# A mixture-of-experts block: scatters that add into one array, and a down bias taken out of the expert loop

**Trace summary.** How to read it: one execution, slowest core, us unless ns; L and a number is a source line. 1 busy time by engine, 2 the same in 40 slices (tenths; PEclk the granted TensorE clock), 3 DMA queues, 4 the chain that set the end, 5 groups by cost and what they waited for, 6 DMA issues and landing times.

```text
span 1626.8 us, 19736 instructions
## 1 busy us (share of the span) xinstructions
PE 1510.0 (93%) x6872; PEld 1067.3 (66%) x6872; DVE 1234.4 (76%) x879; ACT 1025.1 (63%) x789; POOL 362.6 (22%) x326
## 2 busy tenths in 40 slices
PE   6997899975799999999999999999999999999962
PEld 5876677853566666666666666666666666666641
DVE  5479846446488888888888888888888788888886
ACT  4244663234477777777777777777777777777741
POOL 2140000027122222213222212222222222222132
PEclk9999999997899999999999999999999999999976
DMA  7216412645599999999999999999999999999954
GB/s 237 104 53 254 160 52 105 257 174 200 184 357 371 367 368 355 358 373 364 362 370 368 365 366 358 358 372 366 362 366 368 371 367 357 361 369 362 343 218 168
DMA packets 104896, 487.57 MB, mean 300 GB/s; under 512 B 14288, under 2 KB 14800, under 8 KB 71520
## 3 DMA queue, kind: packets, MB, share of 16 engines
q1 hardware_dynamic: 95104, 461.56, 74.6%
q0 software_dynamic: 9760, 25.60, 4.8%
HBM read 457.43 MB, written 29.69 MB: 299 GB/s over the span
## 4 chain that ended last, share of the span: by engine, by line
PE 84%; DVE 5%; issue 3%; POOL 3%; ACT 3%; DMA 1%; SPq 0%; POOLq 0%; ACTq 0%; PEldq 0%; DVEq 0%
PE ps L1396 26%; PE ps L1398 25%; PE ps L1397 25%; PE ps L1633 2%; POOL table_dram L716 2%; PE ps L1618 1%; PE ps L1626 1%; PE ps L1650 1%; DVE score L1092 1%; DVE top L1090 1%; DVE score L1074 1%; PE ps L1480 1%; POOL raw L752 1%; ACT whi L799 1%; DVE wlo L1017 1%
## 5 line engine op out<-in xcount | busy, mean ns | idle before, releaser
L1256 DVE TENSOR_TENSOR lo<-raw,hi 128x2048 fp32r<-128x2048 f32 x384 | 883.2, 2313 | 221.9 <-ACT hi L913 221.9
L913 ACT ACTIVATE hi<-raw 128x2048 fp32r<-128x2048 f32 x384 | 735.4, 1915 | 264.6 <-PE ps L1398 264.6
L1396 PE MATMUL ps<-hi,xeh 128*96 128x512 f32 x1024 | 408.9, 399 | 0.0
L1398 PE MATMUL ps<-hi,xel 128*96 128x512 f32 x1024 | 403.7, 394 | 0.0
L1397 PE MATMUL ps<-lo,xeh 128*96 128x512 f32 x1024 | 403.5, 394 | 0.0
L1396 PEld LDWEIGHTS ps<-hi,xeh 128*96 128x96 f32 x1024 | 166.2, 162 | 80.3 <-issue 13.0
L1398 PEld LDWEIGHTS ps<-hi,xel 128*96 128x96 f32 x1024 | 166.2, 162 | 72.1
L1397 PEld LDWEIGHTS ps<-lo,xeh 128*96 128x96 f32 x1024 | 166.5, 163 | 67.3
L1396 PE MATMUL ps<-hi,aTh 128*96 128x512 f32 x512 | 206.4, 403 | 0.0
L1398 PE MATMUL ps<-hi,aTl 128*96 128x512 f32 x512 | 201.9, 394 | 0.0
L1397 PE MATMUL ps<-lo,aTh 128*96 128x512 f32 x512 | 201.6, 394 | 0.0
(11 more groups left out here) (217 smaller groups left out, 1442.0 us busy)
## 6 DMA issues: line engine op xcount, KB each, us to landing
raw<-in_w_gate_up_dram SPq DMA_DIRECT2D x256, 1024.0 KB, 6.5
raw<-in_w_down_dram SPq DMA_DIRECT2D x128, 1024.0 KB, 6.5
wraw<-in_w_in_dram SPq DMA_DIRECT2D x7, 2048.0 KB, 8.6
y_dram<-zeros SPq DMA_DIRECT2D x4, 2048.0 KB, 21.0
raw<-y_dram SPq DMA_DIRECT2D x4, 2048.0 KB, 8.7
late_dram<-zeros SPq DMA_DIRECT2D x2, 2048.0 KB, 24.3
wraw<-in_w_out_dram SPq DMA_DIRECT2D x2, 2048.0 KB, 8.6
gates<-in_x_dram SPq DMA_DIRECT2D x4, 512.0 KB, 5.1
```

Of the source, the lines that this page charges most:

```text
L913: s.activation(hi[:, half_of(off), :], raw[:, slot_of(off), :], ACT.Copy).then_inc(ehi_done, 1)
L1256: v_.tensor_tensor(lo[:, half_of(off), :], raw[:, slot_of(off), :], hi[:, half_of(off), :].bitcast(F32), ALU.subtract).then_inc(elo_done, 1)
L1396: m_(o, ah, bh, start=start, stop=False)
L1398: return m_(o, al, bh, start=False, stop=stop)
```

**Old kernel.**

- time, median of 3 runs: 1632.85 us (1631.03 to 1633.6)
- profiled execution: its own time: 1628.36 us
- profiled execution: span: 1626.8 us
- TensorE busy: 1510.0 us, 93% of the span
- VectorE busy: 1234.4 us, 76%
- ScalarE busy: 1025.1 us, 63%
- GpSimd busy: 362.6 us, 22%
- mean granted TensorE clock: 0.968

**Task.**

```python
def expert_ffn(h, w_router, b_router, w_gate_up, b_gate_up, w_down, b_down):
    logits = xt @ w_router + b_router
    top_val, top_idx = lax.top_k(logits, EXPERT_TOP_K)
    gate = jax.nn.softmax(top_val, axis=-1)
    ...
    def expert_block(args):
        xb, e = args
        gu = xb @ w_gate_up[e] + b_gate_up[e]
        g, u = gu[:, 0::2], gu[:, 1::2]
        g = jnp.minimum(g, SWIGLU_LIMIT)
        u = jnp.clip(u, -SWIGLU_LIMIT, SWIGLU_LIMIT)
        act = (u + 1.0) * (g * jax.nn.sigmoid(SWIGLU_ALPHA * g))
        return act @ w_down[e] + b_down[e]
    ys = lax.map(expert_block, (xs, blk_e))
    out = jax.ops.segment_sum(ys * row_g[:, None], row_tok, num_segments=T)
...
x = x + expert_ffn(h2, ...)
return rmsnorm(x, norm_final)
```

**Modification.** The expert outputs are scattered with an add into one array, `acc_dram`, which first gets the residual `X`. The down bias of all experts is one product of the tokens' gates (512 x 32, with high and low parts in 96 rows) with `b_down`, added to `X` during the first expert; the loop has no down bias product. The up bias lies in 128 rows, columns 0 to 1023 in rows 0 to 63 and the others in rows 64 to 127, and its four products alternate between the halves. The first gather of expert 1 is issued after six of the sixteen table scatters. Clearing `y_dram` and the late arrays, loading them back and summing them is gone; `acc_dram` is loaded into `X` at the end.

```diff
             def scatter(v):
                 pool.wait_ge(y_scaled, v + 1)
                 hold()
-                pool.indirect_dma_start(y_dram, bass.IndirectOffsetOnAxis(y_tab[:, 1:2], 0), xy[:], None)\
-                    .then_inc(y_out, 16)
+                pool.indirect_dma_start(acc_dram, bass.IndirectOffsetOnAxis(y_tab[:, 3:4], 0), xy[:], None,
+                                        compute_op=ALU.add).then_inc(y_out, 16)
                 pool.wait_ge(y_out, v * 16 + 16)
...
             for j in range(NT * TOPE):
                 pool.indirect_dma_start(table_dram, bass.IndirectOffsetOnAxis(dest[:, j:j + 1], 0),
                                         payload[:, j, :], None).then_inc(table_done, 16)
-
-            pool.wait_ge(rows_turned, 1)
-            first_gather(1)
+                if j == 5:
+                    pool.wait_ge(rows_turned, 1)
+                    first_gather(1)
...
+            for t in range(NT):
+                pool.wait_ge(x_biased, 2 * t + 2)
+                pool.dma_start(acc_t[t], X[:, t, :]).then_inc(acc_set, 16)
...
-            scatter_late(0)
-            pair(0)
-            pair(1)
-            pool.wait_ge(late_out, 16)
+            scatter(E - 2)
             table_rows(y_tab, E - 1, 0).then_inc(ytab_in, 16)
-            pair(2)
-            pair(3)
-            scatter_late(1)
-            pool.wait_ge(late_out, 32)
+            scatter(E - 1)
...
+            v_.tensor_tensor(prod[:], hot[:], payload[:, :, 2].bitcast(F32).unsqueeze(2).to_broadcast([P, NT * TOPE, E]),
+                             ALU.mult).then_inc(g_step, 1)
+            dve.wait_ge(g_step, 1)
+            v_.tensor_reduce(g3[:, :, 0, :], prod[:].rearrange("p (t k) e -> p t e k", t=NT), AX_X, ALU.add)\
+              .then_inc(g_step, 1)
...
+            def add_bias(j):
+                c = slice((j % 2) * 512, (j % 2) * 512 + 512)
+                dve.wait_ge(down_bias_mm, j + 1)
+                v_.tensor_tensor(X[:, j // 2, c], X[:, j // 2, c], ps[:, 4 + j % 2, :], ALU.add).then_inc(x_biased, 1)
...
             def up_bias(v):
                 pe.wait_ge(sel_up_ready, v + 1)
-                for n in range(4):
-                    last = m_(ps[0:CAP, n, :], sel_up[:], bias[:, n * 512:(n + 1) * 512], start=True, stop=False)
+                for n in (0, 2, 1, 3):
+                    r = slice(2 * E * (n // 2), 2 * E * (n // 2) + 2 * E)
+                    c = slice((n % 2) * 512, (n % 2) * 512 + 512)
+                    last = m_(ps[0:CAP, n, :], sel_up[r, :], bias_u[r, c], start=True, stop=False)
                 last.then_inc(up_bias_used, 1)
...
-            def down_bias(v):
-                pe.wait_ge(sel_down_ready, v + 1)
+            def down_bias(j):
+
+                at_least(pe, x_biased, j - 1)
+                c = slice((j % 2) * 512, (j % 2) * 512 + 512)
+                m_(ps[:, 4 + j % 2, :], gT[:, (j // 2) * P:(j // 2 + 1) * P], bias_d[:, c], start=True, stop=True)\
+                  .then_inc(down_bias_mm, 1)
+
+            def down_free(v):
+
+                if isinstance(v, int) and v == 0:
+                    pe.wait_ge(x_biased, 8)
                 at_least(pe, y_scaled, v)
-                for n in range(2):
-                    last = m_(ps[0:CAP, 4 + n, :], sel_down[:], bias[:, F2 + n * 512:F2 + (n + 1) * 512],
-                              start=True, stop=False)
-                last.then_inc(down_bias_used, 1)
```

More of the change, by code:

```diff
@@ L72, in hybrid_block @@
     h2_t = h2_dram.rearrange("(t p) d -> t p d", p=P)
[L73 to L78, removed]
+    acc_dram = late0_dram
+    acc_t = acc_dram[0:T, :].rearrange("(t p) d -> t p d", p=P)
     table_init = table_dram.rearrange("(b s e) w -> s b (e w)", b=BLOCKS, e=E)
@@ L93, in hybrid_block @@
         ident = place(ctx, "ident", [P, P])
-        expert_id = place(ctx, "expert_id", [2 * E, E])
-        sel_up = place(ctx, "sel_up", [2 * E, CAP], F32R)
-        sel_down = place(ctx, "sel_down", [2 * E, CAP], F32R)
+        expert_id = place(ctx, "expert_id", [4 * E, E])
+        sel_up = place(ctx, "sel_up", [4 * E, CAP], F32R)
         gather_tab = place(ctx, "gather_tab", [CAP, 4], U32)
@@ L178, in hybrid_block @@
                     i4 = place(a4, "i4", [P, NT * TOPE])
-                    hot = place(a4, "hot", [P, NT * TOPE, E])
+                    start_sel = place(a4, "start_sel", [P, 2, NT, CAP])
                     mask = place(a4, "mask", [P, NT, E], BF16)
@@ L188, in hybrid_block @@
                     start_tok = place(a4, "start_tok", [P, 2, NT])
-                    start_sel = place(a4, "start_sel", [P, 2, NT, CAP])
+                    hot = place(a4, "hot", [P, NT * TOPE, E])
+                    g3 = place(a4, "g3", [P, NT, 3, E])
         hN = gates[:, 0:KC, :].rearrange("p a b -> p (a b)").rearrange("p (t d) -> p t d", t=NT)
@@ L202, in hybrid_block @@
             xel = place(f1, "xel", [P, KC, CAP], F32R)
-            gu = place(f1, "gu", [CAP, 3, F])
+            gu = place(f1, "gu", [P, 3, F])
             aTh = place(f1, "aTh", [P, KC, CAP], F32R)
             aTl = place(f1, "aTl", [P, KC, CAP], F32R)
-            bias = place(f1, "bias", [2 * E, F2 + D], F32R)
-        bias_raw = gu[0:2 * E, :, :].rearrange("p a b -> p (a b)")
-        g_sw, g_act, u_lin = gu[:, 0, :], gu[:, 1, :], gu[:, 2, :]
+            bias_u = place(f1, "bias_u", [4 * E, F2 // 2], F32R)
+            bias_d = place(f1, "bias_d", [3 * E, D], F32R)
+        bias_u_raw, bias_d_raw = gu[:, 0, :], gu[0:3 * E, 1, :]
+        gT = aTl[0:3 * E, :, :].rearrange("p a b -> p (a b)")[:, 0:T]
+        g_sw, g_act, u_lin = gu[0:CAP, 0, :], gu[0:CAP, 1, :], gu[0:CAP, 2, :]
         ytile = [raw[:, 2 * t:2 * t + 2, :].rearrange("p a b -> p (a b)") for t in range(NT)]
-        late_rows = [ytile[r].rearrange("p (t d) -> p t d", t=NT) for r in range(2)]
         o_rows = ytile[2].rearrange("p (t d) -> p t d", t=NT)
@@ L301, in hybrid_block @@
         up_bias_used = sem("up_bias_used")
-        down_bias_used = sem("down_bias_used")
+        g_step = sem("g_step")
+        g_ready = sem("g_ready")
+        g_turned = sem("g_turned")
+        gT_hi = sem("gT_hi")
+        gT_lo = sem("gT_lo")
         sel_up_ready = sem("sel_up_ready")
-        sel_down_ready = sem("sel_down_ready")
+        down_bias_mm = sem("down_bias_mm")
+        x_biased = sem("x_biased")
+        bias_d_in = sem("bias_d_in")
         zeros_set = sem("zeros_set")
         zeros_out = sem("zeros_out")
[L307 to L312, removed]
+        acc_set = sem("acc_set")
         extra_all = sem("extra_all")
-        extra_out = sem("extra_out")
-        extra_in = sem("extra_in")
-        extra_added = sem("extra_added")
         pool_held = sem("pool_held")
-        pair_sum = sem("pair_sum")
         pu_in = [sem("pu_in0"), sem("pu_in1")]
@@ L341, in hybrid_block @@
         y_out = sem("y_out")
-        yt_in = [sem(f"yt_in{t}") for t in range(NT)]
+        acc_in = [sem(f"acc_in{t}") for t in range(NT)]
         gfin_in = sem("gfin_in")
-        comb = sem("comb")
         o_ready = sem("o_ready")
@@ L447, in _ @@
             sp.wait_ge(zeros_set, 1)
[L448 to L452, removed]
+            sp.dma_start(acc_dram[T:T + CAP, :], zeros[0:CAP, :]).then_inc(zeros_out, 16)
             for g in range(7, 9):
                 group(g)
-            sp.wait_ge(zeros_out, 16 * (TOPE + 2))
+            sp.wait_ge(zeros_out, 16)
             sp.wait_ge(p_turned, N_PT)
@@ L483, in _ @@
             sp.wait_ge(out_mm, 2)
[L484 to L487, removed]
+            for q in range(4):
+                c0 = (q // 2) * (F2 // 2)
+                sp.dma_start(bias_u_raw[E * q:E * q + E, :], b_gate_up[0][:, c0:c0 + F2 // 2]).then_inc(bias_in, 16)
+            for q in range(3):
+                sp.dma_start(bias_d_raw[E * q:E * q + E, :], b_down[0]).then_inc(bias_d_in, 16)
             for t in range(NT):
@@ L502, in _ @@
                 load_down(E - 1, k, E, k - 4)
[L504 to L507, removed]
             sp.wait_ge(extra_ready, 1)
@@ L511, in _ @@
             with sp.If(0 < n_extra):
-                sp.wait_ge(comb, 3 * NT)
                 with sp.Fori(0, EXTRA) as i:
@@ L520, in _ @@
                 sp.wait_ge(extra_all, 1)
[L521 to L528, removed]
+            sp.wait_ge(elo_done, STEP * (E - 1) + DOWN)
             sp.dma_start(g_fin, norm_final.partition_broadcast(P)).then_inc(gfin_in, 16)
-            sp.wait_ge(late_out, 32)
+            sp.wait_ge(y_out, 16 * E)
             for t in range(NT):
-                sp.dma_start(late_rows[1][:, t, :], late_t[1][:, t, :]).then_inc(late1_in[t], 16)
+                sp.dma_start(X[:, t, :], acc_t[t]).then_inc(acc_in[t], 16)
             for t in range(NT):
@@ L579, in _ @@
             g.memset(expert_id[:], 0.0).then_inc(tri_step, 1)
-            for r in range(2):
+            for r in range(4):
                 pool.wait_ge(tri_step, 2 + r)
@@ L641, in _ @@
```

(130 more changed lines are left out.)

**After the run.** The kernel now needs 4.0% less time.

The kernel after takes 1565.42 us (median of 4 runs, 1564.07 to 1567.08) beside 1633.22 us for the kernel before (4 runs on the same chip, 1631.03 to 1633.63): a ratio of 0.9595, with a 95% interval of 0.9573 to 0.9616. The profiled execution after took 1567.08 us, with a span of 1565.5 us; the span before was 1626.8 us, so the two traces explain 61.3 us.

A forecast was written before the change was run, and what follows sets the result against it. The prediction took TensorE's gapless expert loop as the bound, so removed matmuls shorten the run by their length. 19.5 + 10 + 10 + 6 = 45.5 us, from 1632.85 to about 1587 us, between 1570 and 1607.

The forecast's parts named there:

- All four terms of the forecast: Gains expected: down bias 19.5 us, up bias about 10, the end 10, the start 6.
- Down bias, forecast 19.5 us: Expert loop: two down bias products, 0.63 us an expert, disappear; 31 times that is about 19.5 us.
- Up bias, forecast 10 us: Expert loop: four products, 1.09 us, alternate between row halves and overlap; 0.3 us back an expert, about 10 us.
- The end, forecast 10 us: After the loop: without pair sums about 9 us of TensorE's 14.72 us idle goes; last VectorE sums go, about 2 us.
- What the forecast called given back: At the end: the adding scatter may take longer than the plain one, offsetting the removed VectorE sums, about 2 us.
- The start, forecast 6 us: At the start: TensorE's 10.9 us wait for the second gather mostly goes, less some 4 us of new work.
- The 4 us that the forecast charged: At the start: eight new bias products, their sums on VectorE and the gate matrix take some 4 us.
- That clearing the array was not waited for: Clearing the array was not waited for, so its removal was given no gain.
- The strongest way to the other side: Loop: adding scatter over 17 us costs about 30 us per further microsecond; 19 us gives about 1650; slower had chance 0.08.

**Why the time fell by more than was forecast.**

All four terms of the forecast had the right sign and were too small. In the traces the loop gave 36.4 us for the 29.5 us forecast, the end 17.4 for 10, and the start 12.2 for 6; 4.65 us were lost ahead of them, which leaves 61.3 us.

**The main cause is the expert loop.** TensorE is busy in all of 700 to 1300 us in both traces, at a granted clock of 1.00 of full speed, and what one expert costs fell from 36.65 to 35.40 us; the 30 steps from expert 1 to expert 31 took 35.1 us less, out of 61.3 us between the two traces, and the last expert adds 1.25 us. Two parts make the 1.25 us. With the down bias left out of the kernel before, the time fell from 1628.9 to 1605.5 us and the step by 0.80 us. With the up bias of the new kernel put back on one half of the array's rows, the time was 1583.3 us and the step 0.45 us longer. The two add up to the whole.

**A cost that the forecast put at nothing: the residual's store.** Thirty steps of 1.25 us would be 37.5 us, and 35.1 came. Most of the difference is a new wait of TensorE, 1.9 us for the third gather. The chain of waits leads back from it over a scatter and the gather, 8.9 us each, to the store of the residual into the array that is added to, 11.7 us, for which GpSimd waits ahead of its first scatter. Where this store took 14.2 and 14.7 us, TensorE waited 4.2 and 4.5 us. This is read from the traces; no kernel without the store was run.

**Down bias, forecast 19.5 us (31 times the 0.63 us of its two products): right in kind, too small.** It measured 23.4 us. The step counted the group's own time only. The full product behind a group of bias products takes 0.40 us in the chain where others take 0.23, so taking the group away returns 0.63 + 0.17 = 0.80 us.

**Up bias, forecast 10 us (0.3 us an expert from overlap): right in kind, too small.** The four products went from 1.09 to 0.64 us, 0.45 us an expert, 14 us in all. The forecast took this from index products on quarters of the rows without working out a size. The products overlap because two lie on rows 0 to 63 and two on rows 64 to 127, not because they alternate: in the order 0, 1, 2, 3 they took 0.64 us too, and all four on one half 1.10 us. The Trainium skill, "TensorE: Matmul & The Clock Gate", Part 3 (Packing small matmuls), states that products on different row groups run at the same time; the trace agrees, with 0.64 against 1.10 us.

**The end, forecast 10 us (9 us of idle time, and 2 us of last sums less what a slower scatter gives back): the step that failed most, with 17.4 us.** From the up bias of the last expert on, the traces differ by 11.1 + 7.5 = 18.6 us, of which 1.25 us are the loop's. Of the 7.4 us too little, 4.6 lie behind the last instruction of the compute engines, which the forecast did not look at, and 1.8 in the last sums. The stretch up to the scaling of the last rows went as forecast: a VectorE subtraction of two arrays took 11.47 us beside GpSimd's pair sums and 2.29 us without them, TensorE's idle time fell from 14.7 to 5.5 us, and with the pair sums alone left out the kernel before took 8.7 us less. The Trainium skill, "SBUF — State Buffer", Who interferes with whom, states that a VectorE instruction with two inputs in SBUF and a GpSimd instruction that reads SBUF exclude each other; the trace agrees, with 2.29 against 11.47 us. What the forecast called given back, the sums on VectorE against a slower scatter, was a gain of 7.5 us. The chain of waits of the new kernel, 1440 to 1565.5 us, shows that part:

```profile
1542.42 5.29 DMA late_dram<-xy,y_tab
...
1548.12 4.59 DMA X<-late_dram
```

The chain of waits of the kernel before, 1556 to 1627 us, has its last scatter:

```profile
1595.71 4.38 DMA late_dram<-xy,y_tab
```

The last scatter took 5.29 us, adding, where it had taken 4.38, and from the scaled rows to the first norm work 9.9 us passed, where it had been 9.0 to the first sum: that is the give-back, 0.9 us. Against it, the norms of the four tiles, without a sum in front of each, took 9.4 instead of 13.2 us from there to the end of the last VectorE instruction (3.8 us, where the forecast had 2). And behind that instruction the program ended after 4.6 instead of 9.2 us (4.6 us). The last part is SyncE's wait for TensorE's sequencer, in the waits of the kernel before, 1580 to 1626.8 us, and of the kernel after, 1540 to 1565.5 us:

```profile
SPq L83 <- PEq L83: 6.3, 1, 6.3
```

```profile
SPq L79 <- PEq L79: 1.7, 1, 1.7
```

What sets this wait is open. It was 1.4 to 1.7 us in the four kernels whose scatters add, and 6.3 to 6.6 us in the four whose scatters write, among them the new kernel with plain instead of adding scatters (6.6 us, 1571.3 us in all). So the removed sums and loads alone do not shorten it, and it goes with the adding scatter in all eight; how a scatter could act on it no trace shows.

**The start, forecast 6 us: 12.2 us.** With the second gather put back behind all table scatters, 11.6 us of them returned in the trace, and the kernel took 1577.9 us (1573.7 to 1586.1) beside 1566.7 us for one that differs in the order of its four up bias products alone. That the wait for this gather goes was right. The 4 us that the forecast charged for the eight new bias products, their sums and the gate matrix were wrong: with the gather back in its old place, and all of them in, the stretch took 91.6 us where it had taken 92.2. TensorE then waited 8.8 us for the gather in place of 10.9, which fits a part of them running inside that wait. The move was worth more than 8.8 us, and the clock fits the rest: from 400 to 420 us its mean granted value was 0.74 with the gather back in its old place and 0.99 with it early.

**That clearing the array was not waited for** stands unrefuted. The new kernel reached the turning of the residual 4.65 us later (338.5 instead of 333.85), although less is written ahead of it. Two kernels whose code up to that point was that of before, measured apart from the two of the result, reached it at 338.15 and 336.70 us, and the five with the new code at 336.6 to 338.8 us. So the profiled run before was an early one, and nothing shows that the change moved this point.

**The strongest way to the other side did not come.** It needed an adding scatter of over 17 us. It took 8.7 us of waiting against 7.2, and writing instead of adding left the step at 35.39 us: the cost is hidden, as GpSimd still waits for the next values of the up projection (171.6 us from 700 to 1300 us).

**What stays open:** the 6.5 us between the gain of the medians (67.8 us) and that of the two traces (61.3 us). The profiled run before was 4.9 us faster than the median of its kernel, the one after 1.7 us slower. The early stretch of equal code differed by over 4 us between traces, so much of it may lie there. A kernel with the same step and the up bias in another order, on a chip where the kernel before took 1628.9 us, gained 62.2 us.

**What to carry to other kernels.**

Where one engine's stream has no gaps, price a small group by what the stream looks like without it, its edge included: a group of two products of 0.63 us was worth 0.80 us, with the slow start of the product behind it. Products that use half the rows of the array belong on both halves; their order in the program did not matter here. A sum moved to GpSimd to spare VectorE can cost more than it spares: two pairs of sums of 4.6 us held a 2.3 us subtraction for 11.5 us, and TensorE behind it. A store that only has to be done once can still stand in front of a chain: ask what waits for it, as here the third gather did.

**What the runs showed of the hardware.**

- Four products on two halves of the rows, two a half, take 0.64 us where four on one half take 1.10 us. Two of them are under way together in the first 0.2 us even when the program lists both products of one half first; with all four on one half only one is. Whether they are worked off in another order than the program's was not shown.
- An indirect scatter of 96 rows of 4 KB that adds into DRAM landed after a median of 9.9 us in the loop's traffic (17 scatters), a plain one in the otherwise equal kernel after 7.7 us; the last one, behind the loop, took 5.3 and 3.7 us.
- DMA engines that were busy for 96% of the time from 700 to 1300 us before were no limit: with the loop 1.25 us an expert shorter, SyncE still waited mostly for ring slots, 471.7 of 600 us, and the weights landed after 7.8 instead of 6.5 us.
- At the close of the program SyncE waited 1.4 to 1.7 us for TensorE's sequencer in the four kernels with adding scatters and 6.3 to 6.6 us in the four with plain ones, with no instruction of the compute engines in it. Each is one profiled run, and the cause is not known.
- The full product behind a group of bias products on half the rows took 0.40 us where others took 0.23; behind the eight products that turn rows it took 0.24.
